# Second expert matrices fetched by GpSimd on a queue of their own

### What does this kernel compute?

```python
N_EXPERTS, TOP_K, D_MODEL, D_EXPERT, DEPTH = 16, 2, 1024, 1024, 2

def moe_ffn(h, router_w, router_bias, w1, w3, w2):      # w1, w3, w2: (16, 1024, 1024) in each layer
    ...                                                  # each token goes to two experts of one group
    def expert_block(args):
        xblk, e = args
        return (jax.nn.silu(xblk @ w1[e]) * (xblk @ w3[e])) @ w2[e]
    ...                                                  # weighted sum of a token's two experts

for i in range(DEPTH):
    ...                                                  # mixer: Hyena (i = 0), RG-LRU (i = 1)
    x = x + g2 * moe_ffn(h, p['router_w'], p['router_bias'], p['moe_w1'][i], p['moe_w3'][i], p['moe_w2'][i])
```

### What does the change do?

The w2 loads leave SyncE's list. GpSimd, which issued none of the loads, has a loop of its own: for each expert and half it waits for the slot's release, with the same semaphores and counts as before, and issues the load, with two new semaphores for its arrival. Their order among themselves, their size and their slots are as before, and SyncE's list keeps the order of all others.

```diff
-            take(("moe", l, slot), slot, NE if 4 <= slot < 6 else NE // 2)
+            if slot not in (4, 5):
+                take(("moe", l, slot), slot, NE // 2)
...
-                order = (("moe_w1", 0), ("moe_w1", 1), ("moe_w3", 0), ("moe_w3", 1), ("moe_w2", 0), ("moe_w2", 1))
+                order = (("moe_w1", 0), ("moe_w1", 1), ("moe_w3", 0), ("moe_w3", 1))
...
-                def load_last(r, e):
-                    for c in range(4, 6):
-                        load_expert(c, r, e, (MOE_RELEASE[c], NE * l + e))
-
                 if l == 0:
...
-                    load_expert(4, 0, 0, ("pl_mm", pool["y", 3, 3][0] + 1))
-                    load_expert(5, 0, 0, ("z_done", UNITS))
...
-                    load_expert(4, 0, 0, ("o_mm", 16))
-                    load_expert(5, 0, 0, ("o_mm", 16))
...
                 load_first_two(0, 2, range(4), passes_to(0))
-                load_last(1, 1)
                 with sp.Fori(1, NE // UNROLL - 1) as group:
                     for r in range(UNROLL):
                         e = group * UNROLL + r
                         load_first_two(1 - r, e + 1, range(4), passes_to(e - 1))
-                        load_last(r, e)
-                passes = passes_to(NE - 3)
-                load_first_two(1, NE - 1, range(0, 2), passes)
-                load_last(0, NE - 2)
-                load_first_two(1, NE - 1, range(2, 4), passes)
-                load_last(1, NE - 1)
+                load_first_two(1, NE - 1, range(4), passes_to(NE - 3))
+
+        @block.gpsimd
+        def _(gp):
+            w2 = A["moe_w2"].rearrange("l e (k p j) n -> p (l e) k (j n)", p=P, j=2)
+            n = w2.shape[2] // 2
+            W2_FIRST = ((("pl_mm", pool["y", 3, 3][0] + 1), ("z_done", UNITS)), (("o_mm", 16), ("o_mm", 16)))
+
+            def fetch(l, e, half):
+                slot = 4 + half
+                gp.dma_start(ring[:, slot, :].rearrange("p (o k n) -> p o k n", o=1, k=2),
+                             w2[:, l * NE:(l + 1) * NE][:, bass.ds(e, 1), n * half:n * half + n, :]) \
+                    .then_inc(S(f"w2_ready{half}"), 16)
+
+            for l in range(LAYERS):
+                for half, (used, count) in enumerate(W2_FIRST[l]):
+                    gp.wait_ge(S(used), count)
+                    fetch(l, 0, half)
+                with gp.Fori(1, NE) as e:
+                    for half in range(2):
+                        gp.wait_ge(S(MOE_RELEASE[4 + half]), e + NE * l)
+                        fetch(l, e, half)
...
-                        pe.wait_ge(S(f"w_ready{slot}"), 16 * (use + r) + group * 32)
+                        pe.wait_ge(S(f"w2_ready{c - 4}"), 16 * (NE * l + r + 1) + group * 32)
```

More of the change, by code:

```diff
@@ L476, in _ @@
                 w = {m: A[m].rearrange("l e (k p j) n -> p (l e) k (j n)", p=P, j=j)
-                     for m, j in (("moe_w1", 4), ("moe_w3", 4), ("moe_w2", 2))}
-                order = (("moe_w1", 0), ("moe_w1", 1), ("moe_w3", 0), ("moe_w3", 1), ("moe_w2", 0), ("moe_w2", 1))
+                     for m, j in (("moe_w1", 4), ("moe_w3", 4))}
+                order = (("moe_w1", 0), ("moe_w1", 1), ("moe_w3", 0), ("moe_w3", 1))
                 def expert(c, e):
@@ L1245, in arrived @@
                     slot = moe_slot(r, c)
-                    use = where["moe", l, slot][1]
                     if c < 4:
-                        pe.wait_ge(S(f"w_ready{slot}"), 16 * use + group * 16)
+                        pe.wait_ge(S(f"w_ready{slot}"), 16 * where["moe", l, slot][1] + group * 16)
                     else:
-                        pe.wait_ge(S(f"w_ready{slot}"), 16 * (use + r) + group * 32)
+                        pe.wait_ge(S(f"w2_ready{c - 4}"), 16 * (NE * l + r + 1) + group * 32)
                 def extra_pass(r, group, e, n):
```

### What did one profiled run look like?

How to read it: one execution, slowest core, us unless ns; L and a number is a source line. 1 busy time by engine, 2 the same in 40 slices (tenths; PEclk the granted TensorE clock), 3 DMA queues, 4 the chain that set the end, 5 groups by cost and what they waited for, 6 DMA issues and landing times.

```text
span 1536.7 us, 21568 instructions
## 1 busy us (share of the span) xinstructions
PE 1476.2 (96%) x7916; PEld 714.8 (47%) x7917; DVE 606.9 (39%) x1791; ACT 321.6 (21%) x549; POOL 0.2 (0%) x4
## 2 busy tenths in 40 slices
PE   9999999999899999999999899998899999999996
PEld 4554555654444344343343455555244434344433
DVE  5545665433324322321333458754122232322333
ACT  4422222122011011011010247724011101111011
POOL 0000000000000000000000000000000000000000
PEclk9999999999999999999999999999999999999999
DMA  9548667764969999999988701445999999999992
GB/s 357 183 151 309 249 253 270 280 274 166 427 270 404 425 428 425 428 423 429 425 332 338 273 20 55 164 165 220 400 420 424 428 427 420 425 428 427 424 418 111
DMA packets 67713, 495.34 MB, mean 322 GB/s; under 512 B 4480, under 2 KB 21264, under 8 KB 28368
## 3 DMA queue, kind: packets, MB, share of 16 engines
q1 hardware_dynamic: 66048, 489.33, 77.8%
q10 hardware_dynamic: 1616, 5.34, 1.0%
HBM read 493.07 MB, written 1.58 MB: 322 GB/s over the span
## 4 chain that ended last, share of the span: by engine, by line
PE 82%; DMA 8%; DVE 5%; ACT 3%; issue 1%; ACTq 0%; DVEq 0%; SPq 0%
PE PS L875 80%; DMA halves<-in_moe_w 8%; PE PS L879 2%; DVE xc L1935 1%; ACT hT L600 1%; DVE halves L1739 0%; DVE misc L1739 0%; DVE halves L1732 0%; DVE halves L1730 0%; ACT hT L858 0%; DVE halves L1558 0%; DVE halves L1731 0%; ACT halves L665 0%; ACT halves L767 0%; ACT h L666 0%
## 5 line engine op out<-in xcount | busy, mean ns | idle before, releaser
L875 PE MATMUL PS<-halves,hT 128*64 128x512 f32 x3072 | 671.0, 596 | 11.8 <-DMA halves<-in_moe_w 8.9
L875 PEld LDWEIGHTS PS<-halves,hT 128*64 128x64 f32 x3072 | 218.6, 137 | 445.7 <-issue 430.3
L875 PE MATMUL PS<-hT,halves 128*128 128x384 f32 x640 | 214.8, 490 | 0.1
L875 PE MATMUL PS<-halves 128*32 128x512 f32 (+5 forms) x928 | 192.4, 502 | 1.8 <-ACT halves L563 0.7
L875 PEld LDWEIGHTS PS<-hT,halves 128*128 128x128 f32 x640 | 119.3, 190 | 98.0 <-issue 18.2
L2015 DVE COPY misc<-PS 64x512 f32<-64x512 f32 x32 | 21.9, 683 | 314.1 <-PE PS L875 314.1
L875 PEld LDWEIGHTS PS<-halves 128*128 128x128 f32 (+2 forms) x928 | 96.4, 157 | 83.8 <-issue 43.6
L1935 DVE SCALAR_TENSOR_TENSOR xc<-PS,MOD,xc 128x128 f32<-128x128 f32 x336 | 112.4, 409 | 13.8 <-PE PS L875 11.8
L875 PE MATMUL PS<-stack,h 128*128 128x128 f32 x768 | 93.8, 280 | 5.1 <-issue 4.4
L875 PEld LDWEIGHTS PS<-stack,h 128*128 128x128 f32 x768 | 89.8, 195 | 17.8 <-issue 16.2
L638 ACT ACTIVATE hT<-PS 128x512 f32<-128x512 f32 x32 | 19.1, 597 | 306.7 <-PE PS L879 306.7
(11 more groups left out here) (246 smaller groups left out, 1016.6 us busy)
## 6 DMA issues: line engine op xcount, KB each, us to landing
halves<-in_moe_w SPq DMA_DIRECT2D x192, 2048.0 KB, 17.9
halves<-in_ada_w SPq DMA_DIRECT2D x48, 1024.0 KB, 6.5
halves<-in_hy_w_in SPq DMA_DIRECT2D x12, 1024.0 KB, 5.3
halves<-in_rg_w_in SPq DMA_DIRECT2D x4, 2048.0 KB, 19.3
halves<-in_hy_w_out SPq DMA_DIRECT2D x4, 1024.0 KB, 9.3
halves<-in_rg_w_out SPq DMA_DIRECT2D x2, 2048.0 KB, 10.4
halves<-in_rg_wa SPq DMA_DIRECT2D x1, 2048.0 KB, 8.5
halves<-in_rg_wx SPq DMA_DIRECT2D x1, 2048.0 KB, 11.5
```

What stands on the lines that cost most here:

```text
L875: return nc.tensor.matmul(out, lhsT, rhs, start=start, stop=stop)
```

### How fast was the old version?

| | before |
|---|---|
| median of 3 runs | 1546.41 us (1546.27 to 1550.05) |
| the profiled execution | 1538.52 us, span 1536.7 us |
| TensorE (PE) busy | 1476.2 us, 96% of the span |
| VectorE (DVE), ScalarE (ACT), GpSimd (POOL) busy | 606.9 us, 321.6 us, 0.2 us |
| DMA | 495.34 MB, mean 322 GB/s |
| SyncE's queue (q1) | 489.33 MB, 77.8% of the 16 engines' span |
| chain that ended last | PE 82%, DMA 8%, DVE 5%, ACT 3% |
| PE matmuls idle for expert loads | 8.9 us, 8 times |

### Faster or slower?

The kernel now needs 3.3% more time.

The changed kernel takes 1595.67 us (median of 4 runs, 1591.99 to 1597.32) against 1546.34 us before: a ratio of 1.0329, 95% interval [1.0306, 1.0351]. It is slower by 49.3 us. The profiled executions differ by more, 1595.6 us against 1536.7 us of span: the one before, at 1538.52 us, is quicker than all four runs behind its kernel's median (1543.84 to 1550.05 us).

A forecast was written before the change was run, and what follows sets the result against it. The prediction took TensorE, then from about 639 us the w2 loads queued behind first-matrix loads, to set the pace. Removing 2.6 us on four first-layer experts, about 10 us, gave 1537 us, between 1529 and 1562.

The forecast's parts named there:

- at half the rate: Expert loads: w2 on its own queue shares the engines at once, a half landing in about 10 us, both in 20 us.
- the case of a third: Strongest opposite: queues share by packets, w2 gets only a third, time about 1590 us; slower overall had chance 0.25.
- 2.6 us on each of twenty experts more: Loss in the opposite case: both w2 halves take some 29.5 us from the first expert on, giving about 1590 us.
- time to spare: First-matrix loads: they land later, but TensorE needs them much later and their slots come free nearly two experts ahead.
- the 10 us forecast: First expert layer: the excess of a late turn, 2.6 us, goes on four experts, about 10 us.
- The bytes are not late as a whole: Expert loads: a 2 MB load needs 4.9 us at 426 GB/s; w2 spends its 25.63 us behind first-matrix loads issued ahead.
- the late turn of 29.4 us: Expert stages from about 639 us: 25.63 us from w2 issue to landing, then 3.68 us of matmuls freeing the slot.

### Why was the prediction wrong?

**The main cause.** While both had loads to move, the DMA engines served SyncE's queue and GpSimd's equal numbers of packets, and the change gave the second matrices (w2) packets of half the size. A packet is one run of a load: 16 KB for a half of w1 or w3, the first matrices, and 8 KB for a half of w2. In a stretch where a w2 load was late, SyncE's queue moved 563 packets and GpSimd's 566, but 8.18 MB and 4.37 MB: the second matrices had 35% of the bytes, 148 GB/s (4.37 MB in 29.5 us) out of 425. Both halves (4.19 MB) need 28.3 us at that rate, and TensorE leaves them 23 us (its 26.84 us an expert less the 3.68 us of matmuls that free the slot). With the second matrices fetched in 16 KB packets, as the first ones are, and nothing else of the loads altered, the kernel took 1536.59 us, 0.9958 [0.9942, 0.9974] of the time before, instead of 1595.67 us. With the first matrices' packets cut to 8 KB it took 1542.14 us.

**The step that failed.** The prediction of 1537 us said that on a queue of its own the second matrix shares the engines "at half the rate", so that a half lands in about 10 us and both in 20 us. That is a share by queue; the engines shared by packet, and it was 35% of the bytes, with loads of w2 taking up to 29.6 us. The packet sizes could be read beforehand from the loads' shapes, four rows of 4 KB in one and two in the other. The prediction did name the case of a third as its strongest opposite, at about 1590 us, and the changed kernel took 1595.67 us; it gave slower a chance of only 0.25. That the figure is so near is partly luck. Its sum, 2.6 us on each of twenty experts more, gives about 1598 us from the median of 1546.41 us, not 1590 us; and what was measured is nine waits, 36.6 us more in all, and slower matmuls after them, which the sum did not have.

**What held.** The first matrices did have time to spare: with equal packets their loads took up to 51.0 us, and a matmul waited for one expert load in the whole trace, 0.8 us, against 8.9 us before. There was time to be had from the order in which loads land, though less than the 10 us forecast: with equal packets and a queue of their own for the second matrices the kernel took 0.9958 [0.9942, 0.9974] of the time before, which is 4 to 9 us. That its 1536.59 us meets the 1537 us is in part luck, as the kernel before had a median of 1544.53 us in the same comparison. "The bytes are not late as a whole" holds only as long as a lead lasts: six halves an expert need 29.5 us of full engines (12.58 MB at 426 GB/s) and TensorE 26.84 us, so the late turn of 29.4 us that the prediction put down to the order of loads is also the pace of the transfers.

**What was lost, and how.** On one queue the kernel began each expert layer with TensorE at its own pace, 26.84 us an expert, and used up its lead in first matrices; in the first layer it fell back to the pace of the transfers from 639 us on. With a third of the rate for the second matrices TensorE was held to nearly 30 us an expert from 536 us on (59.7 us a pair), and the lead went unused: late in the first layer SyncE waited 16.8 us, up to 798 us, for matmuls to free a slot, and late in both expert layers the DMA engines fell idle in part. Their share was 0.78 and 0.86 in two stretches where before the change it was 0.86 and 1.01:

```profile
760.00:820.00 60.00, 57.65 (x457) 27.92 (x454) 20.53 (x69) 7.37 (x13) 0.00 (x0) 1.00 0.86 359
1300.00:1400.00 100.00, 100.00 (x477) 40.08 (x477) 31.19 (x115) 11.17 (x18) 0.00 (x0) 1.00 1.01 424
```

Matmuls waited 45.5 us for expert loads in place of 8.9 us.

**A cost that was not in the sum.** TensorE's busy time rose by 21.2 us, from 1476.2 us to 1497.4 us, 16.7 us of it in the expert matmuls, which come after the waits (671.0 us to 687.7 us). Their line before the change, and the matmuls after one of the waits of the changed kernel (start us, us; idle before and releaser at the end):

```profile
L875 PE MATMUL PS<-halves,hT 128*64 128x512 f32 x3072 | 671.0, 596 | 11.8 <-DMA halves<-in_moe_w 8.9
```

```profile
565.77 19.93 PE L884 MATMUL PS<-halves,hT 128*64 128x512 f32 x80 [6.71 <-DMA halves<-in_moe_w]
```

After that wait of 6.71 us the granted clock was 0.50 from 566 to 570 us, 1.2 GHz in place of 2.4. The waits before the change were of 1.3 us at most, and the granted clock stayed at 1.00 through them (640 to 760 us). The Trainium skill, "TensorE: Matmul & The Clock Gate", Part 1, calls the throttled clock the default which activity lifts; the trace agrees. So the long waits were paid for more than once: 36.6 us more of waiting came with 16.7 us of slower expert matmuls, and with second matrices in 16 KB packets, where the waits are gone, the expert matmuls took 671.2 us again. The other 4.5 us of busy time can't be put down to the waits. In that run without them TensorE was busy 1490.3 us, 14.1 us more than in the profiled execution before, which is a quick one of its kernel.

**What stays open.** With the packets of both queues halved (8 KB and 4 KB) the kernel took 1608.73 us, again slow. GpSimd also issued some loads late in that run, one after 13.88 us, each 0.34 us after the landing of the load two before it, and what that cost was not separated from the share. The two queues here are one of SyncE and one of GpSimd; whether another engine's queue in place of GpSimd's would share alike was not tried.

### What carries over to other kernels?

A second queue is not half the bandwidth: in these runs each got as many packets as the other while both had work (563 and 566), so its share of the bytes went by the lengths of the runs that its loads are made of. Before an urgent stream is moved to a queue of its own, make its runs as long as those of the stream it competes with, and check the packets and MB of each queue over one late load. Price waits of TensorE of several microseconds at more than their length: after one of 6.71 us the matmuls ran at half the clock for at least 4 us (566 to 570 us).

### What did the runs show of the hardware?

- The Trainium skill, "DMA: Bandwidth & Descriptors", section "Queues, rings and completion order", says that an engine drains a whole packet of typically 9 to 17 descriptors from one queue before it turns to the next. A load here is 8 runs of 16 KB for each of 16 engines, or 16 runs of 8 KB, so turns of about a load each would, by estimate, have given about equal bytes. Measured were equal numbers of runs, which the profile calls packets: 563 to 566 with 16 KB against 8 KB, where the bytes were 8.18 to 4.37 MB, and 468 to 453 and 294 to 284 with equal runs. The measurement decides: a turn was not a load.
- Full engines moved 422 GB/s with all expert loads in 8 KB packets and 428 to 429 GB/s with all of them in 16 KB packets. With the first matrices loaded into 64 partitions at a time it was 231 GB/s.
- GpSimd was busy 0.71 us for a load of 256 runs of 8 KB and 0.53 us for one of 128 runs of 16 KB; one SyncE issue took 9.42 us (median 0.34 us) with the first matrices in loads of 1 MB. With w2 in loads of 1 MB with 256 runs of 4 KB, a fourth load for an expert was issued only 0.34 us after the second had landed.
